# An attention mixer between two mixtures of experts: block order, heads in pairs, and which loads sit in spare buffers

## The chip, the cores and the metric

One Trainium2 chip, one of its cores. The metric is the device time of one execution in microseconds. Every tensor is fp32 in HBM; big projections are computed with fp32r halves (below).

## The reference, cut to what matters

Two layers over 256 tokens of width 1024. Layer 0 has an mLSTM mixer and a mixture of 32 experts (2 per token, hidden width 256), layer 1 an attention mixer and another mixture. All expert weights are read once per layer (about 100 MB). The attention mixer is what the change rebuilds:

```python
kv = (rmsnorm(x, kv_norm) @ kv_w).reshape(S, 6, G=4, dh=64)   # k_cmp, v_cmp, k_slc, v_slc, k_win, v_win
k_cmp, v_cmp = compress(kv[:, 0]), compress(kv[:, 1])          # 15 blocks of 32 tokens, stride 16
q, gates = split(rmsnorm(x, nsa_norm) @ w_q)                   # 16 heads of 64, 3 gates per head
for each head h (group h // 4), each block of 128 queries:
    o_c = softmax(q k_cmp) v_cmp          # 15 columns
    o_s = softmax(causal q k_slc) v_slc   # all selected blocks are in reach: plain causal attention
    o_w = softmax(causal q k_win) v_win   # window 512 > 256 tokens: the same
    o   = g0 o_c + g1 o_s + g2 o_w
h = h + o @ w_out
```

Queries and keys are rotated (the first 16 of 64 columns) before the scores.

## The kernel before, in words

**Loads.** SyncE issues nearly every DMA from one queue, in the order written. Weights go through a ring of 6 buffers of 2 MB (`load`, line 495). Load number n waits on the counter `used` until load n − 6 has been consumed, so the order of the loads is the order in which buffers come free. A mixture takes 6 loads for each quad of 4 experts: two of gate weights, two of up weights, two of down weights. Eight quads make 48 loads; 8 MB of them don't go through the ring but into spare places (`spare_start`, `spare_rest`), which are parts of other buffers that happen to be dead. Before, the spares hold the downs of quad 0 and the ups of quad 1. For layer 1 one 1 MB piece is loaded during attention, one when attention is over (line 517), and 4 MB (`spare_all`, lines 508 and 509) only after the last output projection has freed its ring buffers, because they come behind those waits in the queue.

**Big projections.** `rows(i, x, b)` (its matmuls are line 1541) multiplies all 256 tokens by 512 columns: for each of 8 k steps 6 matmuls of 128x512, since both x and W are split into a rounded part and a remainder: x_hi W_hi + x_hi W_lo + x_lo W_hi. ScalarE writes W_hi (`hi_quarter`, line 441), VectorE W_lo (`lo_quarter`, line 447), in quarters of two k steps, through one W_hi buffer, so the quarters of the next block follow the progress of the present one. `between=` lets small TensorE work run ahead of a k step.

**The mixer of layer 1**, TensorE's order: transposes of h; `rows(8)` (the inputs of the compressed keys and values); a transposition of these (L1880); `rows(9)` with the compression (L1893) in its first four k steps; the second compression product (L1903); `rows(10)`; the gate products (L1914); `rows(11)` and `rows(12)` (queries); transposes of rotated keys and queries (L1935); compressed scores (L1958); their softmax on VectorE and ScalarE, 32 transposes of 15 columns and eight copies (L1436); then a loop over 32 units (2 query blocks x 16 heads). A unit is one head: two score products of 128 rows (L1951; the queries of the other half of the partitions are zeros, which POOL writes), two mask additions (L1952), one `TENSOR_REDUCE` for both maxima (L1412), two exponentials (L842), the normalisation (L1419 to L1422), the transposes of the probabilities (L1978), a copy out of PSUM (L850), and for every two heads the products with the values (L1989, L1995), whose two heads write the two column halves. After it come `rows(13)`, `last_rows(14)`, and the routing of the second mixture.

**The mixture.** For each quad TensorE gathers the rows of the next quad (L1717), multiplies gates and ups (L1774), transposes, and multiplies the downs (L1818). Only after a quad's gates is the ring's oldest pair free.

Of the kernel before, what the change touches and what calls it, by code (L numbers as in the profile page):

```python
# [68 lines left out]
L_KV0, L_CMP, L_KV1, L_Q, L_NOUT = 52, 53, 54, 56, 58  # L69
# [10 lines left out]
SPLIT = list(range(L_A, L_AOUT + 2)) + [L_KV0, L_KV1, L_KV1 + 1, L_Q, L_Q + 1, L_NOUT, L_NOUT + 1]  # L80
# [4 lines left out]
for _n in range(N_LOADS):  # L85
    _count[_n % RING] += 2 if _n == L_CMP else 1 if _n else 0
    LANDED.append(_count[_n % RING])
# [40 lines left out]
def build(nc, x, mlstm_norm, mlstm_w_in, mlstm_gate_bias, mlstm_head_norm, mlstm_w_out, kv_norm, kv_w,  # L128
# [7 lines left out]
    with ctx:  # L136
# [16 lines left out]
        hi_A, hi_N = twin("hi_A", AREA_AT + 11776, [KT, LC]), twin("hi_N", AREA_AT + 3072, [KT, LC])  # L153
        xs_wide = twin("xs_wide", XS_AT, [KT, S])
# [10 lines left out]
        bank = [ctx.enter_context(nc.psum_tensor(f"bank{i}", [P, 512], fp32)) for i in range(8)]  # L165
# [5 lines left out]
        C_BANK = (2, 3, 7)  # L171
        S_BANK = (0, 1, 6)
# [68 lines left out]
        KV = cut(0, 3072, ("p (t u n) -> p t u n", {"t": T, "u": 6}))  # L241
        KVc = cut(0, 3072, ("p (t c n) -> p t c n", {"t": T, "c": 3}))[:, :, 0, :].rearrange("p t (g u d) -> p t g u d", g=NG, u=2)

        QT = cut(3072, 7168, ("p (a r j t) -> p a r j t", {"a": 2, "r": 2, "j": HG}))
        KTn = cut(7168, 8192, ("p (b a t) -> p b a t", {"b": 2, "a": 2}))
        QN = cut(8192, 10240, ("p (t a j r d) -> p t a j r d", {"t": T, "a": 2, "j": HG, "r": 2}))
        cT = cut(10240, 11520, ("p (g t) -> p g t", {"g": NG + 1}))

        PN = cut(8192, 9728, ("p (b n) -> p b n", {"b": NBUF}))
        Pc = cut(9728, 10240, ("p (t h n) -> p t h n", {"t": T, "h": NH}))  # L250
        PcT = cut(10240, 14336, ("p (h t) -> p h t", {"h": NH}))
        PTn = cut(14336, 16384, ("p (b n) -> p b n", {"b": 4}))
# [8 lines left out]
        vcn = sb("vcn", [P, NG, DH])  # L261
        kcT = sb("kcT", [P, 2, NCMP])
        ccoef = sb("ccoef", [P, NH])
        nmax = sb("nmax", [P, NBUF, 2])
        lsum = sb("lsum", [P, NBUF, 2])
        ncoef = sb("ncoef", [P, NBUF, 2])
# [14 lines left out]
        junk = places(8192, 8704, 9216, 15872), places(10240, 10752, 11264, 11776)  # L281

        spare_down = [xs[:, :, :, :].rearrange("p t k q -> p (t k q)"), spare_half[1]]
        spare_up = [xT[0][:, :, :].rearrange("p a b -> p (a b)"), spare_half[0]]
# [29 lines left out]
        spare_in, spare_up_in, spare_used, spare_up_used = map(sem, ("spare_in", "spare_up_in", "spare_used", "spare_up_used"))  # L314
# [39 lines left out]
        qkT_done, qkT_v, qkT_a, qpad_ready, cpad_ready = map(sem, ("qkT_done", "qkT_v", "qkT_a", "qpad_ready", "cpad_ready"))  # L354
# [18 lines left out]
        w_nout = nsa_w_out[0].rearrange("(k p) c -> p k c", p=P)  # L373
# [25 lines left out]
        def in_spare(j, m, first):  # L399

            return first and (j == 0 and m >= 4 or j == 1 and m in (2, 3))

        def moe_load(layer, j, m, first):

            if first and j == 0:
                return L_MOE[layer] + m
            if first:
                return L_MOE[layer] + 4 + m - 2 * (m > 3)
            return L_MOE[layer] + LOADS * j + m - N_SPARE

        def gates_used(layer, i, j, first):

            if first and j == 1:
                return spare_up_used, 4 * layer + 4
            return used, 2 * moe_load(layer, j, 3, first) + 2 + 2 * LOADS * TURN * i

        def down_used(layer, i, j, first):

            if first and j == 0:
                return spare_used, 4 * layer + 4  # L420
            return used, 2 * moe_load(layer, j, 5, first) + 2 + 2 * LOADS * TURN * i

        def hi_of(i):

            n = SPLIT[i]
            return (hi_A if n < L_AOUT + 2 else hi_N), ring_r[n % RING]
# [41 lines left out]
        def _(sp):  # L468
# [28 lines left out]
            def load_moe(layer):  # L497
# [5 lines left out]
                def ups(e, n):  # L503
                    return moe_w_up[layer, e:e + n].rearrange("r (p k) f -> p r (k f)", k=KT)

                def spare_all():

                    sp.dma_start(pair_down_of(spare[0]), downs(0, 2)).then_inc(spare_in, 16)
                    sp.dma_start(spare[1].rearrange("p (r c) -> p r c", r=2), ups(GROUP, 2)).then_inc(spare_up_in, 16)

                def spare_start():

                    sp.wait_ge(*((spare_used, 4) if layer else (hsT_done, 4)))
                    sp.dma_start(spare_down[1].rearrange("p (r f d) -> p r f d", r=1, f=FT), downs(3, 1)).then_inc(spare_in, 16)
                    if layer:
                        sp.wait_ge(oN_done, T * NH // 2)
                        sp.dma_start(spare_up[1].rearrange("p (r c) -> p r c", r=1), ups(GROUP + 3, 1)).then_inc(spare_up_in, 16)
# [3 lines left out]
                def spare_rest():  # L521

                    if layer:
                        spare_all()
                    sp.dma_start(spare_down[0].rearrange("p (r f d) -> p r f d", r=1, f=FT), downs(2, 1)).then_inc(spare_in, 16)
                    if not layer:
                        sp.wait_ge(sq_ready, 3 * T)
                        sp.dma_start(spare_up[1].rearrange("p (r c) -> p r c", r=1), ups(GROUP + 3, 1)).then_inc(spare_up_in, 16)
                    sp.wait_ge(route_done, layer + 1)
                    sp.dma_start(spare_up[0].rearrange("p (r c) -> p r c", r=1), ups(GROUP + 2, 1)).then_inc(spare_up_in, 16)  # L530
# [23 lines left out]

                turn(0, first=True)
# [35 lines left out]
            load(L_KV0, w_kv[:, :, 0:LC])  # L591
            sp.wait_ge(used, 2 * (L_CMP - RING + 1))
# [49 lines left out]
        def _(act):  # L642
# [211 lines left out]
            for u in range(T * NH):  # L854
                if u + 2 < T * NH:
                    exps(u + 2)
# [1181 lines left out]
```

## Time and profile before

| | |
|---|---|
| median of 3 runs | 786.35 us (784.41 to 787.15) |
| the profiled execution | 785.64 us, of which the span (first to last instruction) 783.7 us |
| busy: TensorE, VectorE, ScalarE, POOL | 653.1, 295.2, 197.8, 12.9 us |
| DMA | 239.19 MB, mean 305 GB/s over the span |
| mean granted TensorE clock | 0.929 of full speed |

Read it by stages, not by the shares. Up to about 128 us runs the first mixer, to 352 us the first mixture, to 550 us the mixer of layer 1, then the second mixture. The GB/s row of the page says in which stages the transfers are at their limit. "PE bank L1541" in a chain means TensorE working at the matmuls of that line; "issue" is time in which nothing that the profile shows was waited for.

### The profile page before, as it was taken

The page shows a single profiled execution, that of the slowest core. Times are in us where ns is not written, and L with a number is a line of the kernel's source. Part 1 is how long each engine was busy: PE and PEld are TensorE (multiplying, and loading weights), DVE is VectorE, ACT ScalarE, POOL GpSimd, SP SyncE. Part 2 cuts the span into 40 slices and gives each one's busy share as a digit, 9 for nine tenths or more (in the row PEclk, how much of TensorE's full clock was granted, in tenths as well). Part 3 has the DMA queues.
Part 4 walks back from the last instruction along what each step waited for, and adds up shares of the span by engine and source line. Part 5 has one row for each costly group of instructions (what it writes and reads, how often), then busy time and mean ns, then how long its engine had stood idle before and what let it go on. Part 6 is the DMA issues. An engine that isn't in the chain of part 4 may idle for free.

```text
span 783.7 us, 12526 instructions
## 1 busy us (share of the span) xinstructions
PE 653.1 (83%) x5224; PEld 446.6 (57%) x5224; DVE 295.2 (38%) x703; ACT 197.8 (25%) x459; POOL 12.9 (2%) x15
## 2 busy tenths in 40 slices
PE   7999999999758668677899889989999787685773
PEld 6977886655335235226688777768555453352431
DVE  4573475422120120126385368774632211201103
ACT  5344551211010010006153237772111100100101
POOL 0000000000000000000000300000000000000000
PEclk9999999999898899898899879999999998988978
DMA  9968278698999999999755500012899999999993
GB/s 323 388 177 341 108 274 354 261 420 342 420 418 415 421 417 413 421 368 319 263 215 183 194 0 2 1 55 107 340 412 367 420 414 421 417 414 422 415 405 141
DMA packets 65316, 239.19 MB, mean 305 GB/s; under 512 B 14056, under 2 KB 14192, under 8 KB 48880
## 3 DMA queue, kind: packets, MB, share of 16 engines
q1 hardware_dynamic: 65264, 238.45, 77.9%
q8 instruction: 38, 0.62, 0.3%
q14 instruction: 14, 0.11, 0.0%
HBM read 237.40 MB, written 1.05 MB: 304 GB/s over the span
## 4 chain that ended last, share of the span: by engine, by line
PE 40%; issue 30%; DMA 18%; SPq 7%; DVE 4%; ACT 1%; DVEq 0%; POOLq 0%; POOL 0%; ACTq 0%
PE bank L1541 14%; DMA ring<-in_moe_w_gate 14%; PE bank L1774 5%; DMA ring<-in_moe_w_down 3%; PE bank L1508 3%; PE bank L1951 3%; SPq L587 3%; SPq L495 3%; PE bank L1978 2%; PE bank L1717 1%; PE bank L1958 1%; PE bank L1995 1%; PE bank L1893 1%; PE bank L1818 1%; PE bank L1641 1%
## 5 line engine op out<-in xcount | busy, mean ns | idle before, releaser
L1774 PE MATMUL bank<-ring,xT 128*32 128x256 f32 x1920 | 131.4, 434 | 53.1 <-DMA ring<-in_moe_w_gate 52.1
L1774 PEld LDWEIGHTS bank<-ring,xT 128*32 128x32 f32 x1920 | 72.4, 124 | 113.1 <-issue 84.9
L1125 DVE TENSOR_TENSOR xT<-bank,gains 128x512 f32<-128x512 f32 x16 | 11.1, 691 | 196.3 <-PE bank L1717 196.3
L1818 PE MATMUL bank<-ring,area 128*32 128x512 f32 x384 | 50.4, 671 | 19.5 <-DMA ring<-in_moe_w_down 17.2
L1717 PEld LDWEIGHTS bank<-area,h 128*128 128x128 f32 x512 | 59.4, 192 | 8.4 <-issue 6.6
L763 ACT ACTIVATE xT<-bank,gains 128x128 f32<-128x128 f32 x64 | 18.3, 369 | 173.4 <-PE bank L1717 173.4
L1717 PE MATMUL bank<-area,h 128*128 128x128 f32 x512 | 60.2, 276 | 0.1
L1541 PE MATMUL bank<-ring_r,xs_wide 128*128 128x512 f32 x144 | 57.4, 399 | 0.0
L1729 PE MATMUL bank<-area 128*128 128x512 f32 x112 | 51.8, 605 | 0.0
L447 DVE TENSOR_TENSOR ring_r<-ring,hi_A 128x1024 fp32r<-128x1024 f32 x32 | 38.8, 1222 | 30.6 <-ACT hi_A L441 30.6
L441 ACT ACTIVATE hi_A<-ring 128x1024 fp32r<-128x1024 f32 x32 | 33.7, 1056 | 39.9 <-PE bank L1541 23.4
L1818 PEld LDWEIGHTS bank<-ring,area 128*32 128x32 f32 x384 | 14.7, 120 | 47.0 <-issue 45.6
L1177 DVE TENSOR_TENSOR area<-bank,area 128x256 f32<-128x256 f32 x16 | 6.8, 424 | 89.8 <-ACT area L771 89.8
L447 DVE TENSOR_TENSOR ring_r<-ring,hi_N 128x1024 fp32r<-128x1024 f32 x28 | 33.7, 1219 | 18.2 <-ACT hi_N L441 18.2
L441 ACT ACTIVATE hi_N<-ring 128x1024 fp32r<-128x1024 f32 x28 | 29.1, 1053 | 27.5 <-PE bank L1541 23.7
L1729 PEld LDWEIGHTS bank<-area 128*128 128x128 f32 x112 | 20.1, 189 | 25.9 <-issue 25.9
L1541 PE MATMUL bank<-hi_A,xs_wide 128*128 128x512 f32 x80 | 32.1, 401 | 0.0
L777 ACT ACTIVATE area<-bank 128x512 f32<-128x512 f32 x16 | 9.6, 598 | 88.6 <-PE bank L1818 74.4
L1951 PE MATMUL bank<-area 128*128 128x128 f32 (+1 forms) x128 | 31.7, 359 | 0.0
L1541 PE MATMUL bank<-hi_A,x_lo_A 128*128 128x512 f32 x80 | 31.2, 390 | 0.0
L842 ACT ACTIVATE area<-bank,nmax 128x128 f32<-128x128 f32 (+1 forms) x64 | 26.4, 417 | 18.9 <-DVE nmax L1412 18.6
L1541 PEld LDWEIGHTS bank<-ring_r,xs_wide 128*128 128x128 f32 x144 | 28.0, 194 | 5.3
(277 smaller groups left out, 1008.0 us busy)
## 6 DMA issues: line engine op xcount, KB each, us to landing
ring<-in_moe_w_gate SPq DMA_DIRECT2D x32, 2048.0 KB, 18.8
ring<-in_moe_w_up SPq DMA_DIRECT2D x28, 2048.0 KB, 18.4
ring<-in_moe_w_down SPq DMA_DIRECT2D x28, 2048.0 KB, 20.5
ring<-in_mlstm_w_in SPq DMA_DIRECT2D x5, 2048.0 KB, 20.4
ring<-in_kv_w SPq DMA_DIRECT2D x3, 2048.0 KB, 14.5
ring<-in_mlstm_w_out SPq DMA_DIRECT2D x2, 2048.0 KB, 13.1
area<-in_moe_w_down SPq DMA_DIRECT2D x2, 2048.0 KB, 13.1
area<-in_moe_w_up SPq DMA_DIRECT2D x2, 2048.0 KB, 17.6
```

Source lines behind the costliest of these rows:

```text
L441: act.activation(hi_of(i)[0][:, ks, :], columns(n)[:, ks, :], ACT.Copy).then_inc(hi_ready, 1)
L447: dve.tensor_tensor(hi_of(i)[1][:, ks, :], columns(n)[:, ks, :], hi_of(i)[0][:, ks, :], ALU.subtract).then_inc(parts_ready, 1)
L495: sp.dma_start(columns(n), src).then_inc(load_in[n % RING], 16)
L587: sp.dma_start(dst, src).then_inc(small_in, 16)
L842: act.activation(PN[:, u % NBUF, b * n:(b + 1) * n], bank[S_BANK[u % NBUF]][:, b * n:(b + 1) * n], ACT.Exp, bias=nmax[:, u % NBUF, b:b + 1 ...
L1508: ins = mm(bank[b + t][:, :], xp[:, k, at], w[:, k, :], start=(k == 0 and m == 0), stop=(k == KT - 1 and m == 2))
L1541: ins = mm(bank[b + t][:, :], xp[:, k, at], w[:, k, :], start=(k == 0 and m == 0), stop=(k == KT - 1 and m == 2))
L1717: ins = mm(bank[5 + k // 4][:, k % 4 * P:(k % 4 + 1) * P], h[:, t, k, :], Sel[:, j % 2, t, :], start=(t == 0), stop=(t == T - 1))
L1729: ins = mm(bank[2 * t + b][:, :], GT[:, j % 2, t * P:(t + 1) * P], Y[:, j % 2, b * 512:(b + 1) * 512], start=start, stop=stop)
L1774: ins = mm(bank[4][r * WIN:(r + 1) * WIN, m * F:(m + 1) * F], xwin[:, j % 2, k, r * WIN:(r + 1) * WIN], w[r][:, k, :], start=(k == 0), sto ...
L1818: ins = mm(bank[5 + b][r * WIN:(r + 1) * WIN, :], hidT[:, f, r * WIN:(r + 1) * WIN], w[r][:, f, b * 512:(b + 1) * 512], start=(f == 0), st ...
L1951: mm(s_bank[:, b * n:(b + 1) * n], q_of(hd, t), KTn[:, b, hd // (2 * HG), 0:n], start=True, stop=True)
```

## The change

1. Block order of the mixer: compressed inputs, first queries, second queries, keys, values (before: compressed, two key-and-value blocks, two query blocks). The ring loads follow. Each key block now holds both key kinds and the value block both value kinds, which makes the pieces of these two loads 1 KB instead of 2 KB.
2. The small stages move into `between=`: gate products, transposition of the compressed inputs and three quarters of the compression beside `rows(9)`; the rest beside `rows(10)`; query transposes beside the keys (`rows(11)`); compressed scores, key transposes and the transposes of the compressed probabilities beside the values (`rows(12)`).
3. The split of the inputs of `rows(8)` and the key inputs is made straight from PSUM, by ScalarE and VectorE, without the copy in between. The gain-multiplied inputs of the query blocks are made while `rows(8)` runs.
4. Heads in pairs: two heads of different groups lie on the partitions 0 to 63 and 64 to 127. A score product has 64 rows and 512 columns (both key kinds), one for each half, into two PSUM banks; two mask additions of 256 columns; one maximum over a pair (up to 1024 columns); four exponentials. The loop has 16 steps of a pair. No zeros are written for the queries.
5. The compressed softmax runs once over both query blocks; its probabilities are transposed 8 heads' columns at a time (8 transposes, before 32), and `vcn` holds four shifted copies of the compressed values (its product is made four times, 20 small products in place of 8).
6. Buffers are moved so that the first 8192 columns of `area` are free once the value block is done. Spares now hold the downs of quads 0 and 1; the ups of quad 1 go through the ring. `spare_all` for layer 1 is issued at that point, ahead of the wait for the end of attention. The same exchange of ups and downs holds for layer 0.
7. The output weights come in four transfers of 64 partitions for each of the two loads.

```diff
-L_KV0, L_CMP, L_KV1, L_Q, L_NOUT = 52, 53, 54, 56, 58
+L_KV0, L_CMP, L_KV1, L_Q, L_NOUT = 52, 54, 56, (53, 55), 58
...
         def in_spare(j, m, first):
-            return first and (j == 0 and m >= 4 or j == 1 and m in (2, 3))
+            return first and m >= 4
...
                 def spare_start():
-                    sp.wait_ge(*((spare_used, 4) if layer else (hsT_done, 4)))
-                    sp.dma_start(spare_down[1]..., downs(3, 1)).then_inc(spare_in, 16)
                     if layer:
-                        sp.wait_ge(oN_done, T * NH // 2)
-                        sp.dma_start(spare_up[1]..., ups(GROUP + 3, 1)).then_inc(spare_up_in, 16)
+                        spare_all()
+                    else:
+                        spare_fourth(hsT_done)
+                    if layer:
+                        sp.wait_ge(oN_done, T * PAIRS)
+                        sp.dma_start(spare2_down[1]..., downs(GROUP + 3, 1)).then_inc(spare2_in, 16)
                     else:
                         spare_all()
                 def spare_rest():
-                    if layer:
-                        spare_all()
                     sp.dma_start(spare_down[0]..., downs(2, 1)).then_inc(spare_in, 16)
...
+            rows(9, X_Q, 6, between=beside_q0)
+            rows(10, X_Q, 4, lambda t: pe.wait_ge(projN_read, t + 1), beside_q1)
+            rows(11, X_KV, 6, lambda t: pe.wait_ge(q_ready, t + 1), beside_keys)
+            rows(12, X_KV, 4, lambda t: pe.wait_ge(q_ready, t + 3), beside_values)
...
+            def scores(w):
+                t, a, j = w // PAIRS, w % PAIRS // HG, w % HG
+                n = P * (t + 1)
+                if w >= 2:
+                    pe.wait_ge(eN_ready, 4 * (w - 1))
+                for r in range(2):
+                    at = slice(r * DH, (r + 1) * DH)
+                    mm(bank[w % 2 * 2 + r][:, 0:2 * n]..., QT[at, a, j, t * P:(t + 1) * P], KTn[at, :, a, 0:n], ...)
+                for r in range(2):
+                    ins = mm(bank[w % 2 * 2 + r]...[:, :, t * P:n], ident_b[:, :], mask_qb (both kinds), ...)
+                ins.then_inc(sN_done, 1)
...
+            pe.wait_ge(sc_ready, 1)
+            scores(0)
+            scores(1)
+            for w in range(T * PAIRS):
+                if w + 2 < T * PAIRS:
+                    scores(w + 2)
+                turned(w)
+                if w:
+                    outputs(w - 1)
+            outputs(T * PAIRS - 1)
```

On the other engines, for each pair w of the loop: ScalarE `evac(w)` (two copies), then `exps(w + 2)` (four exponentials); VectorE `normalise(w)` (a reciprocal, a product, four scalings), then `maxima(w + 2)`.

## Rows read from the trace of the kernel before

**Rows 1.** The page: bytes moved in 40 equal slices, and the down products.

```profile
GB/s 323 388 177 341 108 274 354 261 420 342 420 418 415 421 417 413 421 368 319 263 215 183 194 0 2 1 55 107 340 412 367 420 414 421 417 414 422 415 405 141
...
L1818 PE MATMUL bank<-ring,area 128*32 128x512 f32 x384 | 50.4, 671 | 19.5 <-DMA ring<-in_moe_w_down 17.2
```

**Rows 2.** The chain that ended last (start, us, what), from the mixer of layer 1.

```profile
372.11 1.42 DVE area L1301 x2
...
382.18 2.19 PE bank L1893 x32
...
398.95 0.79 PE bank L1903 x16
399.74 11.11 PE bank L1541 x48
411.07 3.70 PE bank L1914 x32
...
436.67 0.85 ACT area L821 x2
...
459.82 4.78 DVE area L1436 x8
...
469.28 0.44 PE bank L1995 x8
471.90 0.44 PE bank L1995 x8
...
491.19 0.43 PE bank L1951 x2
...
494.07 0.87 PE bank L1995 x16
...
498.41 0.87 PE bank L1995 x16
```

**Rows 3.** Timeline of the load queue (start, until the last issue, what).

```profile
148.31 0.93 SPq L550 DMA_DIRECT2D ring<-in_moe_w_down  x2
...
181.76 0.92 SPq L550 DMA_DIRECT2D ring<-in_moe_w_down  x2
...
521.86 0.34 SPq L517 DMA_DIRECT2D area<-in_moe_w_up  x1
...
550.79 0.47 SPq L508 DMA_DIRECT2D area<-in_moe_w_down  x1
...
569.86 0.92 SPq L550 DMA_DIRECT2D ring<-in_moe_w_down  x2
```

**Rows 4.** Stretches: engine busy, then granted clock, DMA share, GB/s.

```profile
180.00:184.00 4.00, 4.00 (x64) 1.93 (x60) 2.14 (x6) 0.60 (x1) 0.00 (x0) 1.00 0.31 80
...
440.00:460.00 20.00, 19.22 (x105) 17.94 (x104) 8.78 (x22) 3.64 (x9) 3.93 (x2) 0.59 0.31 127
...
600.00:604.00 4.00, 4.00 (x52) 1.50 (x48) 2.14 (x6) 0.60 (x1) 0.00 (x0) 1.00 0.71 297
604.00:608.00 4.00, 4.00 (x55) 2.04 (x48) 0.00 (x0) 0.00 (x0) 0.00 (x0) 1.00 0.90 282
```

**Rows 5.** Instruction groups by shape, 353 to 556 us.

```profile
L447 DVE TENSOR_TENSOR ring_r<-ring,hi_N 128x1024 fp32r<-128x1024 f32 x28 | 33.7, 1219 | 18.2 <-ACT hi_N L441 18.2
...
L842 ACT ACTIVATE area<-bank,nmax 128x256 f32<-128x256 f32 x32 | 14.9, 470 | 9.0 <-DVE nmax L1412 8.9
...
L1958 PE MATMUL bank<-kcT,area 128*128 128x15 f32 x64 | 11.0, 323 | 0.8 <-DVE area L1389 0.8
...
L1412 DVE TENSOR_REDUCE nmax<-bank 128x2 f32<-128x512 f32 x16 | 11.0, 687 | 7.1 <-PE bank L1952 7.1
L1422 DVE TENSOR_SCALAR area<-area,ncoef 128x256 f32<-128x256 f32 x32 | 9.9, 350 | 0.6
L850 ACT ACTIVATE area<-bank 128x512 f32<-128x512 f32 x16 | 9.5, 596 | 1.7 <-PE bank L1978 1.4
```

**Rows 6.** Timeline at one change from full products to products in column halves.

```profile
497.97 0.20 PEld L1989 LDWEIGHTS bank<-area,vcn 128*64 128x64 f32 x4 [0.26 <-issue]
```

More of the change, by code:

```diff
@@ L1407, in maxima @@
[L1407 to L1423 removed]
+            lo_quarter(dve, 11, 3)
@@ new lines, in _, with evac_keys, evac_values @@
+            dve.wait_ge(c2_ready, 2)
+            rotate_queries(1)
+            for q in range(3):
+                lo_quarter(dve, 12, q)
+            def evac_keys(t):
+                dve.wait_ge(used, 2 * L_KV1 + 2)
+                dve.wait_ge(projN_read, 6 + t)
+                step(dve.tensor_scalar(Kn[:, t, :, :], bank[6 + t].rearrange("p (b n) -> p b n", b=2), rstd[:, t:t + 1], None, ALU.mult))
+                rotate(Kn[:, t, :, :].rearrange("p b (g d) -> p (b g) d", g=NG), t)
+            def evac_values(t):
+                dve.wait_ge(used, 2 * (L_KV1 + 1) + 2)
+                dve.tensor_scalar(Vn[:, t, :, :], bank[4 + t].rearrange("p (b n) -> p b n", b=2), rstd[:, t:t + 1], None, ALU.mult).then_inc(projN_read, 1)
@@ new lines, in _ @@
+            evac_keys(0)
+            lo_quarter(dve, 12, 3)
+            evac_keys(1)
+            dve.wait_ge(cpad_ready, 2)
+            dve.wait_ge(sc_done, 1)
+            for t in range(T):
+                for r in range(2):
+                    step(dve.tensor_tensor(Pc[:, t, :, :].rearrange("p (a r j) n -> p a r j n", a=2, r=2)[:, :, r, :, 0:NCMP],
+                                           bank[1 + r][:, 0:T * PAIRS * 16].rearrange("p (t a j n) -> p t a j n", t=T, a=2, j=HG)[:, t, :, :, 0:NCMP],
+                                           c("cmask")[:, t * NCMP:(t + 1) * NCMP].rearrange("p (a j n) -> p a j n", a=1, j=1)
+                                           .to_broadcast([P, 2, HG, NCMP]), ALU.add))
@@ L1896, in compress @@
                             ins.then_inc(used, 1)
-            rows(9, X_KV, 4, between=lambda k: compress(k) if k < 4 else None)
-            pe.wait_ge(c1s_ready, 1)
-            for b in range(2):
-                at = slice(b * DH, (b + 1) * DH)
-                for g in range(NG):
-                    ins = mm(bank[b][0:NCMP, g * DH:(g + 1) * DH], c1s[at, g * NCMP:(g + 1) * NCMP], w_cmp2[at, :],
-                             start=True, stop=True)
-                ins.then_inc(c2_done, 1)
@@ new lines, in turn_queries, with beside_keys @@
+            def turn_queries(a):
+                for i in (2 * a, 2 * a + 1):
+                    for m in range(2):
+                        for t in range(T):
+                            ins = nc.tensor.transpose(bank[i][:, m * S + t * P:m * S + (t + 1) * P],
+                                                      QN[:, a, t, 2 * (i % 2) + m, :, :].rearrange("p r d -> p (r d)"), ident)
+                    ins.then_inc(qkT_done, 1)
+            def beside_keys(k):
+                if k == 1:
+                    pe.wait_ge(c2_ready, 2)
+                    pe.wait_ge(projN_read, 4)
+                    turn_queries(0)
+                if k == 4:
+                    pe.wait_ge(kcT_ready, 1)
+                    pe.wait_ge(projN_read, 6)
+                    turn_queries(1)
```

607 lines of the change are left out of this document (313 added, 294 removed).

## The prediction

> **What bounds the kernel now.** I read the page first, then the chain, then the load queue, and the stretches where two of them disagree. The GB/s row [rows 1] has two plateaus at about 418 GB/s, one in each mixture, and between them a valley that ends in zeros: from about 460 us to 520 us nothing is loaded. So the program is two load-bound mixtures with a mixer between them that is bound by compute. A microsecond taken out of the mixer is a microsecond off the end, if the second mixture then starts its loads as much sooner; work saved inside a plateau is worth nothing. In the mixer the chain [rows 2] is nearly all TensorE: a block of 48 matmuls takes 11.1 us, 0.23 us each. It leaves TensorE in two places. After `rows(8)`, at 372.1 us, VectorE evacuates the compressed inputs, TensorE turns them, VectorE copies and splits; the next block's own matmuls begin only behind that and a first compression quarter. And between the end of `rows(12)` (436.7) and the first pair of heads (about 465) there are 28.4 us without a block: transposes, compressed scores, softmax, a 4.8 us run of copies. In part of this the clock granted was low: mean 0.59 from 440 to 460 us [rows 4], that is mostly the 1.2 GHz level, while TensorE worked at products of 15 columns. In the loop TensorE is the chain again, with 2.62 us for two heads in the first query block (469.28 to 471.90) and 4.34 us in the second (494.07 to 498.41) [rows 2].
>
> **Part 1, the order of ring loads in layer 0.** A 2 MB load takes 2.097/418 = 5.0 us. The first quad's gates are done at 148.31 us [rows 3]; from then six loads can be issued, which is 30 us of transfer, to 179.3. The two after them reuse the places of quad 1's last ring loads. Before these are its downs, done at 181.76 [rows 3], and the row of 180 to 184 us shows the hole: 80 GB/s [rows 4], (418 − 80)/418 x 4 = 3.2 us lost. After the change they are its ups, which are done before the downs run; the downs alone take 50.4/16 = 3.1 us [rows 1], the transposes and ScalarE's and VectorE's steps before them more. So the places are free by 178.6 at the latest and the hole closes: **−3.2 us**. The bounds are 0 (another wait opens the same hole) and −3.2.
>
> **Part 2, from the end of rows(8) to the first turned pair.** Before: 372.1 to 465.0, 92.9 us. After, counted on TensorE at full clock, block by block, with 10.9 us for a block (48 x 0.227):
> - `rows(9)`: 10.9 + gate products 3.7 + transposition about 1.3 + three compression quarters 3 x 2.19 = 22.5.
> - `rows(10)`: 10.9 + 2.2 + the second compression product, 0.79 us for 8 products, now 20, so 2.0, + 0.2 = 15.3.
> - `rows(11)`: 10.9 + 16 query transposes. A transpose of 128 columns takes what half a score product of 256 takes, 0.43/4 = 0.11: 1.8. Sum 12.7.
> - `rows(12)`: 10.9 + 64 compressed-score instructions + 16 transposes 1.8. The scores cost 11.0 us in all before [rows 5], mostly at half clock. At full clock the gate products, which load weights of the same 128 columns, take 3.70/32 = 0.116 each, so 7.4. If the two partition halves loaded side by side it would be 3.7, at half clock 11.0. I take 7.4. Sum 20.1.
>
> That is 70.6 us of TensorE. To it come the places where TensorE waits. `rows(8)` itself starts about 0.7 later, as all of query block 0 is transposed before the first pair of k steps is complete. Before `rows(9)` VectorE has four W_lo quarters of 1.22 us [rows 5], eight small remainders, four evacuations and four remainders for the query input, then the first quarter of block 9: about 13.5 us from the first remainder on, while `rows(8)` covers 11.6; 1.6 us stay open. From the end of `rows(12)` to the first turned pair there is a chain that nothing covers: scores 0.8, evacuation of values 0.75, maximum 0.7, four exponentials 1.4, half a normalisation 0.7 = 4.3. For the clock, which fell in the thin stretch before and may fall in these 4.3 us, I add 1.5 (0 to 3). Eight changes to and from 64-row products inside `rows(12)`, at a little over half of the 0.26 us that weight loads stood still at such a change [rows 6]: 1.2. Sum 70.6 + 0.7 + 1.6 + 4.3 + 1.5 + 1.2 = 79.9: **−13.0 us** (−17 to −7).
>
> The other covers: the compressed softmax (about 6.3 us on VectorE and ScalarE) runs while TensorE does four k steps and the key transposes (4 x 1.36 + 0.9 = 6.3); if it is late, the eight transposes at the last k step wait, and the value block behind them, microsecond for microsecond. POOL's writes of zeros are off the path, before and after.
>
> **Part 3, the loop.** For a pair in the second query block, on TensorE: before, four score products (two instructions each, 0.43 [rows 2]) with masks, 1.96; eight transposes 0.87; values 1.08; the rest of 4.34 is about 0.4 of gaps. The trace shows what the change needs, on the other side of the array: the value products of two heads write two column halves, and 16 instructions of 128 columns take 0.87 us, 0.054 each, while a full-width score instruction of 256 columns takes 0.43/2 [rows 2], 0.107 for 128. Halves run side by side. I take the same for halves of the rows: two products of 512 columns then take 0.85 and not 1.7, masks 0.25. New sum: 1.1 + 0.87 + 1.08 + 0.4 = 3.45, and one more change of tile shape, between the 64-row scores and the 128-row masks. At such a change TensorE's weight loads stood still for 0.26 us [rows 6]; I take 0.2. So 3.65. ScalarE: 4 x 0.47 + 2 x 0.60 = 3.1; VectorE: a maximum over 1024 columns about 1.2, by 0.687 for 512, + 0.4 + 4 x 0.31 = 2.85 [rows 5]. Both stay under TensorE. In the first query block TensorE has 2.35, ScalarE and VectorE about 2.1: 2.4. Loop: 8 x 2.4 + 8 x 3.65 = 48.4, before 54.2: **−5.8 us** (−9 with free shape changes, +4.4 if row halves run one after the other).
>
> The Trainium skill, "TensorEngine Tiling (Array Packing)", Tiling Modes, says that changing the tiling mode drains TensorE. The trace agrees, with the 0.26 us. This speaks against the change: three changes for each pair where there were two. By the rule without a price the sum would be the same as by the row.
>
> **Part 4, the second mixture.** The 4 MB of `spare_all` now go out some 100 us earlier, in the idle valley. I cost this at nearly nothing. Before, they are issued at 550.79 [rows 3] and with what stands around them make 8 MB, 20 us of transfer, done at 571.5; the next ring load can't be issued before the first quad's gates are done, 569.86 [rows 3]. The places are the same 20 MB in both kernels; loaded earlier, they only leave the queue empty until the gates are done. What is gained is the 1.6 us by which the backlog outlasts the gates. The hole of Part 1 is here too: (418 − 297 + 418 − 282)/418 x 4 = 2.5 us between 600 and 608 [rows 4], with the backlog in front of it; I take 2.3. **−3.9 us** (0 to −4). The transfers with 1 KB pieces and the four-fold output loads have 40 us and more until they are used.
>
> **Sum.** 3.2 + 13.0 + 5.8 + 3.9 = 25.9. The profiled execution took 785.64 us (span 783.7, and 1.9 around it), 0.7 under the median of 786.35. 785.64 − 25.9 = 759.7; I say 760. About 0.3% (2.4 us) is what a measurement can tell from no change.
>
> **Rivals.**
> - *Row halves run one after the other.* Then a pair costs 0.85 more in the second block and 0.43 in the first: 8 x 1.28 = 10.2, so 770. For it: no row of before has two products that differ in the rows alone. Against: the column halves. 0.12.
> - *The exchange of ups and downs moves the hole instead of closing it.* A later place in the ring is late by as much; 3.2 + 3.9 lost: 767. For it: five quads later the loads are the bound anyway. Against: the margins above, 0.7 us and more. 0.1.
> - *A small stage is late in front of a block* (the softmax at the last k step, or the keys' rotation): 5 to 10 us on TensorE, 765 to 770. 0.07.
> - *The change costs no drains and no clock*: Part 2 gets 2.7 and the loop 3.2 back: 754. 0.12.
> - *Bytes loaded earlier are bytes off the plateau*: 4.19/418 = 10 us more, 750. Against it the ring, as in Part 4. 0.04.
> - *Slower: the pairs run in series.* Only two score buffers of a pair, one transposition bank per head and two probability buffers. If nothing overlapped, a pair of the second block would take scores 1.1, maximum 1.2, exponentials 1.8, normalisation 1.6, transposes 0.9, copies 1.2, values 1.1 = 8.9 and one of the first about 5.9: 118 us in place of 54, 830 in all. It decides from 1.6 us more for each pair than I count (25.9/16). Against it: two pairs are in flight, and the chain from one pair's exponentials to those of the pair after next (about 5 us) fits in two periods. 0.03.
>
> My forecast has 0.52, with a range of its own of 755 to 765. The range that leaves out no more than 2 in 10 reaches from 752 (free drains) to 768 (a lost exchange), and leaves out serial halves, the far case and the slower one. Faster 0.96, same 0.01, slower 0.03.
>
> **What would show it.** The stretches around 178 to 184 us at 418 GB/s throughout. Blocks 8 to 12 end to end, without a gap over 2 us, to about 445 us; the first turned pair near 449. Score products that start in twos within a few ns, and pairs 2.4 and 3.65 us apart. 4 MB loaded near 440 us, and after the last output block a hole in the loads until the first gates. I would be wrong if the plateau of the second mixture did not move up with the mixer, or if the small stages stretched the blocks by more than their own matmuls.

## The result, and the profile after

The changed kernel takes 750.39 us (median of 4 runs, 749.01 to 751.52), the kernel before 786.45 us beside it (4 runs, 784.41 to 787.15): a ratio of 0.9545, with a 95% interval of 0.9519 to 0.9571. That is 36.1 us less where 25.9 were forecast, and 750.4 lies below the range of 752 to 768. The direction held; the sizes did not.

Both profiled executions, cut at the same events, show where the 36 us are. "Turned" are the transposes of the probabilities of the first pair of heads. Each cut is the start of the instruction named, and a stage ends where the next begins.

| stage of the profiled execution | before, us | after, us | difference | forecast |
|---|---|---|---|---|
| start to the first mixer's h | 128.5 | 127.6 | −0.9 | 0 |
| mixture 1, to its last output row | 223.5 | 221.9 | −1.6 | −3.2 |
| to the first turned pair | 113.5 | 95.5 | −18.1 | −13.0 |
| to the last value product (the loop) | 56.0 | 44.8 | −11.2 | −5.8 |
| to the mixer's last h | 28.9 | 26.9 | −1.9 | 0 |
| mixture 2 and the end | 233.3 | 231.0 | −2.3 | −3.9 |
| span | 783.7 | 747.7 | −36.0 | −25.9 |

From the page of the changed kernel, the row of bytes in 40 slices that answers to [rows 1].

```profile
GB/s 322 387 184 394 114 187 350 263 418 415 420 414 417 420 414 420 416 407 345 314 172 219 287 138 202 1 62 220 205 423 414 419 416 415 421 414 417 419 400 107
```

The dip inside the first plateau (342 in [rows 1]) is gone, and the valley is shorter: one slice near zero in place of three. The plateaus are as high as before.

The chain of the changed kernel from the block after `rows(8)` on (start, us, what), against [rows 2].

```profile
371.58 1.62 PE banks L1603 x6
373.20 3.50 PE banks L1955 x32
...
382.15 2.20 PE banks L1944 x32
...
401.88 0.95 PE banks L1986 x29
...
423.02 1.00 PE banks L2025 x16
424.02 1.58 PE banks L1603 x6
...
438.32 0.87 PE banks L2039 x8
...
440.58 0.63 PE banks L2057 x4
...
448.44 0.44 PE banks L2093 x8
...
450.64 0.44 PE banks L2093 x8
...
465.99 1.06 PE banks L2057 x4
467.05 0.33 PE banks L2060 x2
467.38 0.87 PE banks L2075 x8
468.25 0.37 PE banks L2087 x4
468.62 0.87 PE banks L2093 x16
469.49 1.06 PE banks L2057 x4
...
472.12 0.87 PE banks L2093 x16
...
491.87 11.16 PE banks L1603 x48
```

L1603 is the block's line, L1955 the gate products, L1944 a compression quarter, L1986 sixteen of the twenty small products of the second compression product, L2025 the compressed scores, L2057 the scores of a pair, L2060 its masks, L2075 its transposes, L2087 its products with the compressed values, L2093 those with the other values. From 371.58 to 441.56 us the chain does not leave TensorE: the small stages do run between the k steps of the blocks. The pairs are 450.64 − 448.44 = 2.20 us apart in the first query block and 469.49 − 465.99 = 3.50 us in the second.

Stretches of the changed kernel (busy time of PE, PEld, DVE, ACT and POOL, then granted clock, DMA share and GB/s), against [rows 4]:

```profile
150.00:180.00 30.00, 28.01 (x310) 15.16 (x313) 9.14 (x21) 5.06 (x12) 0.00 (x0) 1.00 1.01 421
180.00:184.00 4.00, 4.00 (x72) 2.08 (x64) 1.28 (x5) 0.60 (x1) 0.00 (x0) 1.00 1.02 408
...
338.00:342.00 4.00, 3.26 (x16) 0.68 (x16) 0.00 (x0) 0.00 (x0) 0.00 (x0) 0.57 1.05 388
...
440.00:460.00 20.00, 17.98 (x155) 10.77 (x155) 16.21 (x54) 17.16 (x80) 0.00 (x0) 1.00 0.81 316
...
528.00:532.00 4.00, 3.93 (x31) 3.33 (x30) 2.89 (x12) 1.45 (x6) 0.00 (x0) 1.00 0.12 47
532.00:536.00 4.00, 4.00 (x69) 2.29 (x67) 2.14 (x6) 0.00 (x0) 0.00 (x0) 1.00 0.02 4
...
568.00:572.00 4.00, 4.00 (x68) 2.00 (x64) 2.03 (x6) 0.60 (x1) 0.00 (x0) 1.00 1.03 409
```

The holes of 80 and of 297 GB/s are closed. The second one began some 30 us after the first quad's gates of mixture 2 were done (569.86 us before, 536.15 now), so its place in the changed kernel is about 566 to 574 us. From 440 to 460 us the granted clock is 1.00, the 2.4 GHz level, where it was 0.59. And the queue that had a backlog in front of the second mixture is now empty from 528 to 536 us, as forecast. Its loads (start, until the last issue, what) show why:

```profile
441.02 0.47 SPq L502 DMA_DIRECT2D area<-in_moe_w_down  x1
441.54 0.51 SPq L503 DMA_DIRECT2D area<-in_moe_w_down  x1
...
536.15 0.88 SPq L552 DMA_DIRECT2D ring<-in_moe_w_up  x2
```

The 4 MB go out at 441 us; the next load into the ring waits for the first quad's gates until 536.15.

### The profile page after: what moved, and what is told of

Read it like the earlier page. It is cut to its first block, busy times and chain, and to the rows that moved or that the text cites. A ratio compares the mean times of both kernels' runs of the same rounds, so it can differ in the third digit from the quotient of the medians.

```text
span 747.7 us, 12246 instructions
## 1 busy us (share of the span) xinstructions
PE 624.8 (84%) x5128; PEld 416.3 (56%) x5128; DVE 279.4 (37%) x634; ACT 197.4 (26%) x465; POOL 7.9 (1%) x13
## 4 chain that ended last, share of the span: by engine, by line
PE 45%; issue 31%; DMA 16%; DVE 5%; ACT 1%; SPq 1%; DVEq 0%; POOLq 0%; POOL 0%; ACTq 0%
DMA ring<-in_moe_w_down 16%; PE banks L1603 15%; PE banks L1872 4%; PE banks L1648 3%; PE banks L1570 3%; PE banks L1828 3%; PE banks L1779 2%; PE banks L2057 2%; PE banks L2075 1%; PE banks L1944 1%; PE banks L2093 1%; PE banks L1791 1%; DVE ring_r L444 1%; DMA ring<-in_mlstm_w_in 1%; PE banks L1703 1%
## 5 line engine op out<-in xcount | busy, mean ns | idle before, releaser
L1828 PE MATMUL banks<-ring,xT 128*32 128x256 f32 x2048 | 134.6, 421 | 45.7 <-DMA ring<-in_moe_w_gate 44.4
L1828 PEld LDWEIGHTS banks<-ring,xT 128*32 128x32 f32 x2048 | 74.3, 121 | 106.4 <-issue 74.4
L1165 DVE TENSOR_TENSOR xT<-banks,gains 128x512 f32<-128x512 f32 x16 | 11.1, 692 | 183.7 <-PE banks L1779 183.7
L1779 PEld LDWEIGHTS banks<-area,h 128*128 128x128 f32 x512 | 59.4, 192 | 8.4 <-issue 6.6
L1872 PE MATMUL banks<-ring,area 128*32 128x512 f32 x320 | 43.6, 694 | 22.1 <-DMA ring<-in_moe_w_down 20.7
L1779 PE MATMUL banks<-area,h 128*128 128x128 f32 x512 | 60.2, 276 | 0.1
L1603 PE MATMUL banks<-ring_r,xs_wide 128*128 128x512 f32 x144 | 56.1, 390 | 0.0
L1791 PE MATMUL banks<-area 128*128 128x512 f32 x112 | 51.8, 605 | 0.0
L1791 PEld LDWEIGHTS banks<-area 128*128 128x128 f32 x112 | 20.1, 189 | 25.9 <-issue 25.9
L1603 PE MATMUL banks<-hi_A,xs_wide 128*128 128x512 f32 x80 | 32.1, 401 | 0.0
L1603 PE MATMUL banks<-hi_A,x_lo_A 128*128 128x512 f32 x80 | 31.2, 391 | 0.0
L1603 PEld LDWEIGHTS banks<-ring_r,xs_wide 128*128 128x128 f32 x144 | 27.1, 188 | 5.0
L1230 DVE COPY area<-banks 128x512 f32<-128x512 f32 x16 | 11.1, 692 | 49.6 <-PE banks L1872 43.8
```

What stands on the lines that cost most here:

```text
L1165: dve.tensor_tensor(xwin[:, j % 2, KT // 2:KT, :], bank[6][:, :].rearrange("p (k n) -> p k n", k=KT // 2), gains[:, G_MOE + layer, KT // 2 ...
L1603: ins = mm(bank[b + t][:, :], xp[:, k, at], w[:, k, :], start=(k == 0 and m == 0), stop=(k == KT - 1 and m == 2))
L1779: ins = mm(bank[5 + k // 4][:, k % 4 * P:(k % 4 + 1) * P], h[:, t, k, :], Sel[:, j % 2, t, :], start=(t == 0), stop=(t == T - 1))
L1791: ins = mm(bank[2 * t + b][:, :], GT[:, j % 2, t * P:(t + 1) * P], Y[:, j % 2, b * 512:(b + 1) * 512], start=start, stop=stop)
L1828: ins = mm(bank[4][r * WIN:(r + 1) * WIN, m * F:(m + 1) * F], xwin[:, j % 2, k, r * WIN:(r + 1) * WIN], w[r][:, k, :], start=(k == 0), sto ...
L1872: ins = mm(bank[5 + b][r * WIN:(r + 1) * WIN, :], hidT[:, f, r * WIN:(r + 1) * WIN], w[r][:, f, b * 512:(b + 1) * 512], start=(f == 0), st ...
```

## The experiments

Ratios are against runs of the kernel before on the same chip, with 95% intervals. Changes are against the changed kernel, except in the first.

**The exchange of ups and downs alone**, in the kernel before:

```diff
-            return first and (j == 0 and m >= 4 or j == 1 and m in (2, 3))
+            return first and m >= 4
...
-                return L_MOE[layer] + 4 + m - 2 * (m > 3)
+                return L_MOE[layer] + 4 * j + m
...
-                    sp.dma_start(spare[1].rearrange("p (r c) -> p r c", r=2), ups(GROUP, 2)).then_inc(spare_up_in, 16)
+                    sp.dma_start(pair_down_of(spare[1]), downs(GROUP, 2)).then_inc(spare_up_in, 16)
```

> The kernel before, with only the exchange of quad 1's ups and downs between spares and ring, in both layers. Theory (the hole in the loads behind the sixth load after the first gates closes): the stretches 176 to 188 us and 600 to 608 us run at 418 GB/s; by the holes' size 3.2 + 2.3 us less, but the trace of the changed kernel shows that TensorE gave part back at the end of layer 0's mixture, so 3 to 6 us off 786.4. Rival (the exchange only moves the hole): within 1 us of before.

It took 781.72 us beside 787.32, ratio 0.9934 (0.9906 to 0.9963): 5.2 us less by the ratio. Its stretches, in which mixture 2 lies 3.5 us earlier than before:

```profile
180.00:184.00 4.00, 4.00 (x68) 2.03 (x64) 1.91 (x6) 0.60 (x1) 0.00 (x0) 1.00 1.02 410
...
600.00:604.00 4.00, 4.00 (x62) 2.15 (x55) 0.25 (x1) 0.47 (x1) 0.00 (x0) 1.00 1.04 413
```

Both holes are closed by the exchange and nothing else, and the time follows: its profile has 2.4 us less in mixture 1 and 1.5 less in mixture 2. The rival in which the hole only moves is refuted.

**Both heads of a pair on one half of the rows.** The second head's scores then come from the first head's half of queries and keys; nothing else differs.

```diff
                 for r in range(2):
-                    at = slice(r * DH, (r + 1) * DH)
+                    at = slice(0, DH)
```

> The changed kernel, both score products of a pair read the lower half of the partitions (the second head's scores are thereby those of the first; the output is not the reference's). Numbers of products, columns, masks and changes of tile shape are the same. Theory (halves of the rows run side by side, which is worth half of the products' time): the four score instructions of a pair take about 2.1 us in place of 1.06 in the second query block and 0.85 to 1.0 in place of 0.53 in the first; 8 x 1.06 + 8 x 0.4 = about 11 us slower than 750.4, 760 to 762. Rival (the gain came from fewer, longer products): within 2 us of 750.4.

It took 762.34 us, ratio 0.9669 (0.9617 to 0.9721). Its chain:

```profile
477.01 1.91 PE banks L2057 x4
...
481.36 1.91 PE banks L2057 x4
```

The four instructions take 1.91 us where the changed kernel's take 1.06, and the pairs are 4.35 us apart and not 3.50. The 0.85 between them is two instructions of 0.43: side by side, the second head's products cost nothing. The loop took 55.5 us and not 44.8. Not all of these 10.7 us are lost overlap: the granted clock, 1.00 in the changed kernel from 440 us to the end of the loop, was 0.62 from 448 to 452 us and lower still in the next stretch,

```profile
452.00:456.00 4.00, 4.00 (x22) 2.73 (x21) 2.12 (x9) 2.56 (x13) 0.00 (x0) 0.53 1.01 409
```

and the first three pairs are 3.40 and 3.94 us apart, the next ones 2.62 (2.36, 2.43 and then 2.20 in the changed kernel). Beyond the steady distance these first pairs need 2.1 us, in the changed kernel 0.4, so about 1.7 us are the clock's. So the two row halves do overlap, and 9.0 us of the loop's gain rest on that. Why the clock fell here and not in the changed kernel is open.

**The masks between the two products of a pair**, which adds two changes of tile shape to each of 16 pairs, and also keeps the halves from overlapping:

```diff
                        start=True, stop=True)
-                for r in range(2):
```

> The changed kernel with a pair's order product, mask, product, mask in place of product, product, mask, mask. The two products can't overlap, as in the run with the same half, and there are two more changes of tile shape for each pair. Theory (a change costs about 0.1 to 0.2 us): 11 us for the lost overlap + 16 x 2 x 0.15 = 5, so 764 to 768. Rival 1 (changes cost nothing here): the same as the run with the same half, 760 to 762. Rival 2 (a change costs the full 0.26 us of the row of before): 770.

It took 767.26 us, ratio 0.9744 (0.9691 to 0.9798), and its loop 61.0 us. Its chain:

```profile
484.56 1.05 PE banks L2057 x2
485.61 0.22 PE banks L2059
485.83 1.05 PE banks L2057 x2
...
489.21 1.05 PE banks L2057 x2
```

The kernel with both heads on one half has the same serial products. Its pairs in the second query block are 4.35 us apart, these 4.65 (489.21 − 484.56): 0.30 us for two changes of shape, 0.15 us each, with all that the masks lose by standing apart. This distance decides between theory and rivals, a price of nothing and one of 0.26 us; the totals alone, with intervals that overlap, would not. The loops differ by more, 5.5 us, as the granted clock was low for longer here: 0.65, 0.50 and 0.57 in the three stretches from 448 to 460 us. In the changed kernel the pieces of a pair, 1.06 + 0.33 + 0.87 + 0.37 + 0.87, add up to its 3.50 us: its three changes leave no gap, and what they cost is inside the pieces.

**The compressed scores and softmax behind `rows(12)`** in place of beside it:

```diff
-                if k < 4:
-                    t, a = k // 2, k % 2
...
-                if k == 7:
-                    pe.wait_ge(pc_ready, 1)
...
             rows(12, X_KV, 4, lambda t: pe.wait_ge(q_ready, t + 3), beside_values)
+            for k in range(4):
+                compressed_scores(k)
+            pe.wait_ge(pc_ready, 1)
```

> The changed kernel, but the compressed scores and the eight transposes of their probabilities stand behind the last block, not in its between-steps; VectorE and ScalarE keep their order. Theory (interleaving is worth the softmax's latency, about 6 us, and whatever the clock loses in the gap): 6 to 9 us slower than 750.4, 757 to 760; the gap of TensorE ahead of the transposes is about 6 us. Rival (the savings came from cheaper small stages alone, wherever they stand): under 2 us slower.

It took 760.57 us, ratio 0.9658 (0.9608 to 0.9707). Its timeline on TensorE (start, us, what, idle before and what ended it):

```profile
437.12 4.91 PE L2034 MATMUL banks<-kcT,xT 64*128 64x15 f32 x64
447.63 1.97 PE L2047 MATMUL banks<-const,area 128*128 128x128 f32 x8 [5.61 <-DVE area L1462]
449.53 1.23 PE L2060 MATMUL banks<-area,xT 64*128 64x256 f32 x4
```

The way to the first turned pair took 102.6 us; the changed kernel's took 95.5, and 96.5 in its second profile (below). TensorE waits 5.61 us for the softmax, and works more slowly behind it: eight transposes take 1.97 us where eight take 1.04 in the timeline of the changed kernel, four scores of the first query block 1.23 and not 0.70. The clock did not fall in the wait, though. It was granted at 1.00 from 437 to 439 us, and at half of that before the compressed scores were done:

```profile
440.00:444.00 4.00, 2.02 (x20) 1.91 (x18) 1.73 (x5) 0.00 (x0) 0.00 (x0) 0.50 0.99 419
```

It stayed at 0.50 until 452 us. So the gap, the clock and 4.91 us for 64 instructions that take 4.00 beside the block make up the price, and no run here takes them apart. By the medians the kernel is 10.2 us above the changed one, a little more than expected; its profile lost another 2.6 us up to the end of mixture 1, where the two programs are the same.

**The changed kernel again**, on the chip of the next three:

> The changed kernel itself, as the base of the three other runs on the same chip. Both theories: 0.9545 of before, 750 us.

It took 753.0 us (749.47 to 757.34), ratio 0.9566 (0.9528 to 0.9603).

**The 4 MB of the second mixture issued at the end of the mixer**, as before the change:

```diff
-                    if layer:
-                        spare_all()
-                    else:
+                    if not layer:
                         spare_fourth(hsT_done)
...
+                    if layer:
+                        spare_all()
```

> The changed kernel, but the 4 MB of spare loads of layer 1 are issued where they were before: behind the loads that wait for the last output block. Theory (the places are the same 20 MB, and an earlier load only empties the queue sooner): 0 to 2 us slower than the changed kernel (the backlog outlasts the first gates by about 1.6 us). Rival (bytes loaded earlier are bytes off the plateau): 10 us slower.

It took 750.84 us, ratio 0.9541 (0.9514 to 0.9569), beside 0.9566 with the early loads. The intervals overlap: loading 4 MB some 76 us earlier (441.02 and 516.69 us) is worth nothing that the totals can show. The stages of the profile show a little: mixture 2 takes 231.7 us here, 231.0 and 230.9 with the early loads. The ring's places, not the bytes, set when the second mixture's loads run: the first ring load behind the gates goes out 19.5 us after the mixer's last h in both.

**An earlier start of the mixer.** The transposes of h are made chunk by chunk for both query blocks, so that the first pair of k steps is ready first, and VectorE prepares the query input and the first W_lo quarter of block 9 ahead of the mean square:

```diff
+            for q in range(3):
+                x_quarter(dve, X_Q, xT[1], True, q)
+            lo_quarter(dve, 9, 0)
+            x_quarter(dve, X_Q, xT[1], True, 3)
             mean_square(2)
...
-            x_quarters(dve, X_Q, xT[1], True, None)
...
-            for q in range(3):
+            for q in (1, 2):
                 lo_quarter(dve, 9, q)
...
-            for t in range(T):
-                pe.wait_ge(h_ready, 7 + t)
...
+            transposes(h, 8, h_ready, xt_done)
             rows(8, X_KV, 4)
```

> The changed kernel with the old order of the transposes of h (k pairs first, both query blocks) and with VectorE doing block 9's first quarter ahead of the fourth remainder, the mean square and a fill of zeros. Theory (TensorE reaches the transposes 4 us after h is complete, so taking query block 0 first only makes the first k pair later; and TensorE waits 1.4 us at block 9 for VectorE): 2 to 2.6 us faster than the changed kernel. Rival (both waits move into the next block, where VectorE is still behind): within 0.5 us.

It took 747.45 us (746.72 to 750.03), ratio 0.9498 (0.9471 to 0.9525). One line of the changed kernel and two of this one, on TensorE, show the stall and that it is gone:

```profile
371.58 0.47 PE L1603 MATMUL banks<-hi_N,x_hi_q 128*128 128x512 f32 x1 [1.21 <-DVE ring_r L444]
```

```profile
370.12 0.39 PE L1606 MATMUL banks<-hi_N,x_lo_kv 128*128 128x512 f32 x1
370.35 0.39 PE L1606 MATMUL banks<-hi_N,x_hi_q 128*128 128x512 f32 x1
```

Block 9 follows block 8 with no gap. The way to the first turned pair is 93.3 us where it was 95.5 and 96.5, so the rival in which both waits only move is out, and this kernel is the fastest so far. Its interval and that of the changed kernel on the same chip do not meet, but it does meet the interval of the run with the late loads (0.9514 to 0.9569) and that of the changed kernel's first runs (0.9519 to 0.9571). The size of the gain therefore rests on the profiles, 2.2 or 3.2 us on this way. How much each of the two edits has in it was not tried.

**The same with a changed tail of the loop**: the copies that empty the value banks, and the reads of outputs, moved by one or two pairs.

```diff
-                if w == 0:
+                if w == 2:
                     evac_values(1)
-                if w % 4 == 1 and w > 4:
-                    read_outputs(w // 4 - 1)
+                if w in (5, 9, 14):
+                    read_outputs((w - 1) // 4 - 1)
```

> As the run before it, and in the loop the evacuation of the second values goes from step 0 to step 2 and the third read of outputs from step 13 to step 14, out of the way of the normalisations that TensorE waits for (0.66 us at the start and 0.6 us at the end of the loop). Theory: 1.0 to 1.3 us faster than the run before it. Rival (other waits take their place): no difference.

It took 748.01 us, ratio 0.95 (0.9475 to 0.9525): not to be told from the kernel without the new tail. The loop is 44.0 us in its profile, and 44.8 or 44.9 in all six profiles of the unchanged loop; the totals are too coarse to show 0.8 us.

The program up to `rows(8)` is the same in the changed kernel and in the three others of this group, yet mixture 1 took 221.9 and 223.4 us in the two profiles of the changed kernel, and 221.6, 221.7 and 223.4 us in the others. The loads are not the reason. In 40 us from the first ring load behind the first gates (first row: before, second: the changed kernel, third: this last kernel) they move

```profile
148.31:188.31 40.00, 38.01 (x408) 21.39 (x409) 10.41 (x24) 6.30 (x15) 0.00 (x0) 1.00 0.91 363
```

```profile
147.40:187.40 40.00, 38.01 (x408) 21.39 (x409) 10.42 (x24) 6.30 (x15) 0.00 (x0) 1.00 0.98 400
```

```profile
150.46:190.46 40.00, 38.01 (x408) 21.39 (x409) 10.42 (x24) 6.29 (x15) 0.00 (x0) 1.00 0.99 401
```

and 400 or 401 GB/s in the other three. Against before that is 37 x 40/418 = 3.5 us of transfer regained, in every execution. The stretches have to start at the same event: taken from 150 to 184 us in all of them, this last kernel seems to regain only half as much, as its gates are done 3 us later. The two long mixtures lost their time on TensorE. The first row is of this last kernel, ahead of its first gates, which are done 22.1 us after the first mixer's h where the changed kernel needs 19.8; the second is of the changed kernel's second profile, among the last products of the mixture.

```profile
132.00:136.00 4.00, 4.00 (x9) 2.21 (x9) 2.63 (x15) 0.00 (x0) 0.39 (x1) 0.50 1.01 423
```

```profile
342.00:346.00 4.00, 3.19 (x11) 1.00 (x4) 0.69 (x1) 0.00 (x0) 0.00 (x0) 0.50 1.05 388
```

In both stretches the changed kernel's first profile has a granted clock of 1.00; between them it has one of 0.57, from 338 to 342 us. Why the same program is granted less in some executions is open.

**The compressed scores on one half of the rows**; those of the odd heads then come from the even heads' halves:

```diff
                         for r in range(2):
-                            at = slice(r * DH, (r + 1) * DH)
+                            at = slice(0, DH)
                             col = ((t * 2 + a) * HG + j) * 16
```

> The changed kernel, all 32 compressed score products read the lower half of the partitions (the second head of a pair thereby gets the first one's compressed scores; the output is not the reference's). Theory (their time is that of loading weights of 128 columns, and two halves of the array load side by side): a group of 16 instructions takes 1.8 to 1.9 us in place of 1.00, the four groups 3.3 us more in all, so 3 us slower than the changed kernel, 753 to 754. Rival (they are cheap for another reason, the short moving side or the place beside the block): 1.00 us a group as before, no difference.

It took 752.67 us, ratio 0.9574 (0.9508 to 0.964), which the total can't tell from the changed kernel. Its chain can:

```profile
422.49 1.88 PE banks L2025 x16
424.37 1.58 PE banks L1603 x6
425.95 1.88 PE banks L2025 x16
```

A group takes 1.88 us in place of 1.00, 3.5 us over the four, as expected; the median is 2.3 us above that of the changed kernel's first runs. These short instructions, each a weight load with 15 columns behind it, run in parallel on two row halves, as the long products do.

## Why the prediction missed

It ordered the parts rightly and named what would carry them. By the profiles it was 10.1 us short: Part 2 gave 5.1 us more than its term, Part 3 gave 5.4 more, the stretch after the loop 1.9 and the start 0.9, for which nothing was counted, and Parts 1 and 4 gave 3.2 less. The 0.9 is no gain of the change: the start takes 127.4 to 129.3 us in the profiles of kernels in which it is the same.

**Part 2, 5.1 us too little.** The mis-sized term is the compressed scores in `rows(12)`: 64 instructions at the rate of the gate products, 7.4 us. They took 4 x 1.00 = 4.0. The case "if the two partition halves loaded side by side" (3.7) was written down and not taken, although Part 3 argued for just that overlap in the products; the run on one half shows that this was the difference. The second term is the 1.5 us for the clock: it stayed at 1.00 in the changed kernel, with TensorE busy 17.98 of 20 us. That it can fall just there is seen in the two runs whose halves don't overlap. The second compression product, all twenty of its small products, took 1.50 us (401.33 to 402.83) where 2.0 were counted.

In the other direction the blocks were counted too cheaply. Their 192 matmuls took 46.5 us and not 4 x 10.9 = 43.6: 0.8 us because a block that nothing interrupts takes 11.1 [rows 2], and 2.1 us because these four are interrupted. That is the sign of being wrong that the prediction had named, the blocks stretched by more than the small stages' own matmuls; it did appear, and the cheaper small stages outweighed it. In all, the four blocks with what stands beside them took 69.0 us (371.58 to 440.58), where 71.8 were counted with the 1.2 us for changes of shape. The stall before `rows(9)` (1.21 idle, 1.6 forecast) and the fill to the first turned pair (440.5 to 444.9, 4.4 where 4.3 were forecast) were near. The kernel with the earlier start shows that the stall could be had as well.

**Part 3, 5.4 us too little, of two kinds.** 1.8 us are a misreading of the kernel before: the loop was taken to last 54.2 us, but its last value products are these, on its timeline,

```profile
520.78 1.04 PE L1995 MATMUL bank<-area 128*64 128x128 f32 x16
```

so it lasted 56.0, from 465.5 to the start of the last of them at 521.5. The rest is the price of a pair, 2.20 and 3.50 us where 2.4 and 3.65 were forecast, 8 x 0.2 + 8 x 0.15 = 2.8, and 0.8 at the ends of the loop. The prediction had read about 0.4 us of gaps into the 4.34 us of a pair before, and kept them. There were none: its pieces in the chain are 2.08 for scores and masks, 1.03 for transposes and 1.24 for all value products. In the changed kernel too the 0.4 us for gaps and the 0.2 for one more change of shape are nowhere in the chain. The work itself was counted too cheaply in part: scores with masks took 1.39 us and not 1.1, all value products 1.24 and not 1.08, transposes 0.87 as forecast. The argument from column halves to row halves held, and the run on one half shows it.

The Trainium skill, "TensorEngine Tiling (Array Packing)", Key Properties under Tiling Modes, has both rules that meet here: a change of tiling mode drains TensorE, and different tiles can load weights and multiply in parallel. The runs fit both and give each a size: 0.15 us for a change added around one short mask, against 0.85 us for a second head whose products are free.

**After the loop, 1.9 us where nothing was forecast.** The same block `rows(13)` took 12.79 us before and 11.16 after; the exchange alone left it at 12.79. Before, its first part ran at a lower clock (first row: before, second: after):

```profile
523.00:528.00 5.00, 4.04 (x12) 3.24 (x13) 5.00 (x7) 3.32 (x5) 0.00 (x0) 0.73 0.52 203
```

```profile
491.00:496.00 5.00, 4.13 (x18) 3.46 (x19) 5.00 (x7) 4.26 (x6) 0.00 (x0) 1.00 0.64 210
```

That a clock term can lie behind the change, too, was not asked. Why it is higher after, no experiment took apart: the wait in front of the block is nearly as long (2.14 us before, 1.85 after).

**Parts 1 and 4, 3.2 us too much together.** The holes closed as forecast, and counted from the first gates the loads of mixture 1 regained 3.5 us. But in the profile the mixture gained 1.6 us and not 3.2, and 2.4 with the exchange alone. Near the end TensorE waits for the last quad's down weights, where before it waited for ScalarE, and in the changed kernel it is granted 0.57 from 338 to 342 us. Of the two rows that follow, the first is after, the second before; the same 16 down products take 3.26 and 1.92 us:

```profile
338.74 3.26 PE L1863 MATMUL banks<-ring,area 128*32 128x512 f32 x16 [1.52 <-DMA ring<-in_moe_w_down]
```

```profile
342.17 1.92 PE L1809 MATMUL bank<-ring,area 128*32 128x512 f32 x16 [0.47 <-ACT area L773]
```

With the exchange alone these products took 1.92 us at a clock of 1.00, so the lower clock accounts for the step from 2.4 to 1.6 us. Why only 2.4 of the 3.5 us that the loads regained reach the mixture's end is not shown.

In mixture 2 the gain was 2.3 us of 3.9. The exchange alone gave 1.5 where 2.3 were counted, and the early 4 MB some 0.7 (231.7 us with the late loads, 231.0 with the early) where 1.6 were counted. The rival that counted their bytes (10 us, 750) is refuted although its time is the one that came. The 5.2 us of the exchange alone are in its profile 2.4 and 1.5 in the mixtures; the rest lies in stages that the exchange doesn't change.

**The rivals.** Serial row halves, a hole that moves, and pairs in series are excluded: by the run on one half, by the exchange alone, and by pairs 3.50 us apart. A small stage that comes late did not happen; the softmax put outside gives its price, 6.1 to 7.1 us on the way to the first turned pair. Nearest was "no drains and no clock" (754, 0.12): in the changed kernel the clock cost nothing and no drain stands as a gap in the chain, though 0.15 us for each change that was added in the loop shows that they are not free.

## What to carry to other kernels

Instructions that use one half of the array's rows, long ones and also short ones whose weights are loaded for each, are to be priced in pairs wherever the two halves alternate. Small products that other engines must answer are best put between the steps of a large one: here that hid the softmax and the granted clock stayed up, at a price of 2.1 us on four interrupted blocks. Loads issued earlier are worth next to nothing while the places they leave are filled only when a later consumer is done. Where two executions are compared, the stretches must start at the same event, not at the same time; and a stage's end must be read off its last instruction. A run that takes one thing away can lose clock beside it, so the price of the thing is read from stretches with equal clocks.

## What the runs showed of the hardware

- Two products of 512 columns on the two row halves took 1.06 us (two instructions each), on the same half 1.91 us.
- Weight loads of 64 rows and 128 columns with products of 15 columns: 16 in 1.00 us on alternating halves, 1.88 us on one.
- An added change of tile shape cost 0.15 us, with one short mask between two changes.
- In the run with the compressed scores behind the block, the granted clock fell from 1.00 to 0.50 by 440 us while TensorE was still busy with them, ahead of an idle time of 5.61 us; eight transposes at 0.50 took 1.97 us, at 1.00 1.04 us.
- With both heads' products on one row half the granted clock was 0.62 and 0.53 from 448 to 456 us, and 1.00 in the changed kernel, whose idle time ahead of that stretch is the longer one (1.37 us against 0.94).
- A block of 48 matmuls took 11.16 us at a granted clock of 1.00, and 12.79 us when it was 0.73 in the 5 us around its start.
- The same loads, counted from the same event, moved 400 or 401 GB/s over 40 us in five executions, while the stage around them took 221.6 to 223.4 us.
